# Filler products on TensorE between the last whole expert rows and ahead of the last three

**Profiler page.** How to read it: one execution, slowest core, us unless ns; L and a number is a source line. 1 busy time by engine, 2 the same in 40 slices (tenths; PEclk the granted TensorE clock), 3 DMA queues, 4 the chain that set the end, 5 groups by cost and what they waited for, 6 DMA issues and landing times.

```text
span 377.1 us, 4404 instructions; the slowest of 8 cores (371.7 to 377.1 us)
## 1 busy us (share of the span) xinstructions
PE 276.4 (73%) x1468; PEld 170.6 (45%) x1468; DVE 243.4 (65%) x570; ACT 147.5 (39%) x372; POOL 104.5 (28%) x107
## 2 busy tenths in 40 slices
PE   6787999999999989955558685097653546666554
PEld 2665557567686666855434232063221322222222
DVE  2779688678999789790996345953439734443443
ACT  1632223599367532212464324242322522222233
POOL 2000000233594000163166444054431263250000
PEclk9998999999989999995888579889755675555556
DMA  7999999999993999999999999999999999999970
GB/s 185 350 339 324 341 323 313 317 326 344 329 324 116 312 279 352 318 330 332 328 335 326 332 335 332 330 332 327 335 339 328 333 333 336 337 338 332 328 268 29
DMA packets 18329, 117.53 MB, mean 312 GB/s; under 512 B 2178, under 2 KB 2178, under 8 KB 6530
## 3 DMA queue, kind: packets, MB, share of 16 engines
q0 software_dynamic: 9648, 67.11, 52.9%
q1 hardware_dynamic: 8514, 50.08, 41.0%
q10 hardware_dynamic: 146, 0.07, 0.1%
HBM read 117.00 MB, written 0.26 MB: 311 GB/s over the span
## 4 chain that ended last, share of the span: by engine, by line
DMA 42%; PE 30%; DVE 13%; issue 7%; ACT 3%; POOL 2%; SPq 1%; POOLq 0%; another core or an unknown queue 0%; DVEq 0%; ACTq 0%
DMA ring<-in_experts,expert 15%; DMA ring<-in_experts,half_row 8%; DMA ring_more<-in_experts,expert 7%; DMA ada_early<-in_ada 6%; PE bank L1586 4%; PE bank L1226 4%; PE bank L1227 3%; PE bank L1228 3%; DMA wa_raw<-in_w_a 3%; DMA wqo_raw<-in_w_qo 3%; PE bank L1424 2%; PE bank L1544 2%; PE bank L1295 2%; DVE dot_junk L1194 1%; DVE ada_raw L821 1%
## 5 line engine op out<-in xcount | busy, mean ns | idle before, releaser
L1586 PE MATMUL bank<-ring,diag 128*64 128x256 f32 x352 | 67.3, 527 | 46.7 <-ACT diag L790 41.9
L1194 DVE CUSTOM_DVE_ANT_0 dot_junk<-ring,h_tok 128x1024 f32<-128x1024 f32 x44 | 53.2, 1225 | 51.0 <-DMA ring<-in_experts,expert 48.1
L541 POOL DMA_INDIRECT ring<-in_experts,expert x41 | 47.1, 1149 | 96.6 <-PE bank L1586 50.6
L1586 PEld LDWEIGHTS bank<-ring,diag 128*64 128x64 f32 x352 | 35.3, 185 | 82.6 <-issue 79.2
L1586 PE MATMUL bank<-ring_more,diag 128*64 128x256 f32 x160 | 33.9, 557 | 27.2 <-ACT diag L790 25.7
L786 ACT ACTIVATE gelu<-dots 128x1 f32<-128x1 f32 x64 | 12.8, 200 | 90.6 <-DVE dots L1194 88.8
L1194 DVE CUSTOM_DVE_ANT_0 dot_junk<-ring_more,h_tok 128x1024 f32<-128x1024 f32 x20 | 24.2, 1224 | 28.0 <-DMA ring_more<-in_experts,expert 27.8
L1586 PEld LDWEIGHTS bank<-ring_more,diag 128*64 128x64 f32 x160 | 16.1, 192 | 45.5 <-issue 44.7
L541 POOL DMA_INDIRECT ring_more<-in_experts,expert x20 | 21.5, 1075 | 40.5 <-PE bank L1586 31.5
L506 POOL TENSOR_TENSOR wv_lo<-wv_raw,wv_hi 128x512 fp32r<-128x512 f32 x5 | 6.3, 1277 | 77.2 <-ACT wv_hi L593 68.8
L790 ACT ACTIVATE diag<-half_sum,coef 128x64 f32<-128x64 f32 x64 | 22.3, 348 | 11.6 <-PE bank L1586 9.7
(11 more groups left out here) (293 smaller groups left out, 510.9 us busy)
## 6 DMA issues: line engine op xcount, KB each, us to landing
ada_raw<-in_ada SPq DMA_DIRECT2D x8, 1024.0 KB, 16.7
wa_raw<-in_w_a SPq DMA_DIRECT2D x8, 896.0 KB, 12.4
ada_early<-in_ada SPq DMA_DIRECT2D x6, 1024.0 KB, 17.3
wqo_raw<-in_w_qo SPq DMA_DIRECT2D x8, 512.0 KB, 11.3
wout<-in_wout SPq DMA_DIRECT2D x4, 1024.0 KB, 13.5
wq<-in_wq SPq DMA_DIRECT2D x4, 1024.0 KB, 10.8
wg<-in_g SPq DMA_DIRECT2D x4, 1024.0 KB
x<-in_x SPq DMA_DIRECT2D x4, 512.0 KB, 8.9
```

The costliest lines, as they stand in the source:

```text
L541: pool.indirect_dma_start(out=ring_slot(n), out_offset=None, in_=experts, in_offset=bass.IndirectOffsetOnAxis(ap=expert[:, pair, k:k + 1], ...
L1194: V.tensor_tensor_reduce(out=dot_junk[:, n % 2, :], in0=ring_slot(n)[:, 0:D], in1=h2_tok[:, :], scale=1.0, scalar=0.0, op0=ALU.mult, op1=A ...
L1586: ins = mm(y_bank[k][below(half), 0:D // 4], diag[:, n % 2, :], v[:, c], start=(n == 0), stop=(n == SLOTS - 1))
```

**Starting point.**

| | core 6 (slowest) | core 7 | core 3 |
|---|---|---|---|
| span, us | 377.1 | 375.4 | 374.2 |
| mean granted TensorE clock | 0.811 | 0.833 | 0.818 |

**Reference program.**

```python
# h: (tokens, 1024); eb: 8 heads x 16 experts = 128 indices per token; gb: their gates
a = einsum('nd,nkd->nk', xb, u_tab[eb])
y = einsum('nk,nkd->nd', gb * gelu(a), v_tab[eb])
x = x + g2 * y
out = rmsnorm(x, final_g)
```

**Change tried.**

`fill(n)` issues n products of the constant matrix `ones` with a quarter of a resident weight tile into `end_bank[1]`, whose earlier contents have been read by then; nothing reads the results. One follows each of rows 55 to 59, and five follow row 60, the last whole one, ahead of the waits for row 61.

```diff
+            def fill(n):
+
+                for _ in range(n):
+                    mm(end_bank[1][:, 0:256], ones[:, :], wg2[:, 0, 0:256], start=True, stop=True)
+
             for n in range(SLOTS):
...
                 add_experts(n)
+                if WHOLE - 6 <= n < WHOLE:
+                    fill(1 if n < WHOLE - 1 else 5)
```

**Outcome.** Run time stayed within half a per cent, down by 0.4%.

| | before | after |
|---|---|---|
| median of 20 runs each, us | 378.91 | 377.63 |
| ratio of after to before, 95% interval | | 0.996 (0.9942 to 0.9978) |
| profiled execution: time; span of the slowest core, us | 379.04; 377.1 | 377.59; 375.7 |
| mean granted clock over the 8 cores | 0.811 to 0.833 | 0.834 to 0.843 |

The kernel became faster by 0.4% (1.5 us of 378.9; the interval reaches from 0.8 to 2.2 us). One profile further down, that of nine fillers, is read on cores 0 to 3 only, because two cores of the other die ran at a lower clock in that execution.

What follows compares the result with a forecast made beforehand. The kernel's end waits for gathered rows, not TensorE; only the stretch behind their landing can shrink. +0.4 overrun less 2.4 gained, some 0.2 us either way by the clock's moment: about -1.8 us, 376.9 us, range 376.0 to 378.1.

Steps and rivals of the forecast that it cites:

- the products behind the first landing: Kernel end: gathers land regardless of TensorE; only the stretch behind, 4.55 us of row products in the wait chain, can change.
- The gain of 2.4 us: Last three rows: 5.21 us at the low clock, about 2.8 us warm, so at most 2.4 us can be won.
- The overrun of 0.4 us: Behind row 60: five low-clock fillers take 4.2 us, to 366.7, 0.5 us past the landing at 366.19; +0.4 in the sum.
- the clock's moment: Fillers before the last rows: when the high clock comes, within the fillers at the latest, shifts the sum some 0.2 us.
- The loss of the clock: Clock rises at row 57, falls back; slow fillers, rows 0.5 to 1 us late and still 5.2: 379.5 us; slower 0.05.

Runs made afterwards that it cites:

- nine fillers: The change with nine filler products behind row 60 instead of five, against the kernel before: ratio 0.9964 (0.9948 to 0.9981).
- second series: The changed kernel as it stands, run again beside the runs with nine filler products behind row 60, against the kernel before: ratio 0.9947 (0.9928 to 0.9966).

**Why the prediction was right.**

**The main cause.** TensorE runs the last three rows of experts (61 to 63) at its high clock, where they ran at the low one: on the slowest core 3.60 us instead of 5.21, on the mean of eight cores 4.06 instead of 4.83 in one profile and 3.58 in another. They stand directly ahead of the final norm, so the kernel ends earlier: by 1.5 us (ratio 0.996, 0.9942 to 0.9978), and in a second series by 2.0 us (0.9947, 0.9928 to 0.9966). The evidence that it is the clock: with fillers of one element in the same places the granted clock stayed at 0.50 on most cores, the three rows took 4.88 us, and the kernel took as long as before (ratio 0.9996, 0.9962 to 1.003). The times alone resolve about 1 us each way, so that these rows are the source of the gain rests on the traces, with which the times agree. The Trainium skill says in "TensorE: Matmul & The Clock Gate", section "What's actually happening": the slow state is the default, and activity releases it. The trace agrees: 0.50 up to 350 us, 1.00 from 352 us, after rows and fillers had filled most of the gaps.

**What bounds the place.** The prediction said that the gathered rows arrive when they do and that only the products behind the first landing can be shortened. That held: row 61 starts at 363.3 us on the mean of the eight cores before and at 364.0 us after, so in these two profiles nothing was gained in the transfers. It starts anywhere from 360.4 to 366.3 us on the eight cores of the kernel after, a spread larger than the gain; that it started at 366.19 us on the slowest core before and at 366.33 us on the slowest after is luck, and makes the two easy to compare.

**The gain of 2.4 us: the largest term, and it came out at 1.6.** The prediction took 5.21 us at the low clock less about 2.8 us at the high one. The 2.8 us is right as TensorE's own time: with the v waits of rows 62 and 63 taken away, seven of eight cores needed 2.81 us. What it left out is that the v halves of the last three rows are gathered one by one, and that rows 62 and 63 each wait for their own, 1.26 us behind the one before. At the low clock a row is due every 1.62 us ((5.21 - 1.98) / 2) and the landings are hidden; at the high clock one would be due every 0.87 us ((2.81 - 1.08) / 2), and the landings show. The three rows thus take 2 x 1.26 + 1.08 = 3.60 us, and 0.8 us of the 2.4 is not to be had. The spacing is that of the slowest DMA engine, which has eight packets of 4 KB for each half, 155 ns apart: 1.24 us. The Trainium skill says in "DMA: Bandwidth & Descriptors", section "Why a DMA increments its semaphore by 16 and not by 1", that the engines of a transfer finish independently and that the semaphore counts them all. The trace agrees: ahead of the last landing the DMA share is 0.07, one engine of sixteen on this core.

**The overrun of 0.4 us did not happen.** The prediction let the five fillers run at the low clock, 4.2 us, past the landing. With the single fillers behind rows 55 to 59 the clock was high by row 58 on every core, sooner than the prediction had it; the five behind row 60 took 2.42 us and ended early. It does happen when the singles are left out: the five then took 2.94 to 4.62 us and row 61 followed them without idle time. So the two errors had opposite signs on the slowest core, and that the total came close is in part luck: -2.4 + 0.4 with 0.2 for the clock's moment gave -1.8, and the rows say -1.6 and no overrun.

**A term that the prediction did not have.** Of the 1.6 us that the rows won on the slowest core 0.24 us did not reach the end. From the start of row 61 to the first product of the final norm the time fell from 6.19 to 4.82 us, by 1.37 us, because the other engines had handled more of the finished sums beside TensorE's slow products (0.98 us of idle time ahead of the norm's product before, 1.22 after). The spans of the two slowest cores differ by 1.4 us.

**The loss of the clock, named as the way to a slower kernel, is real but partial.** The prediction feared an early rise, a fall, and then slow fillers and slow rows. The early rise came on every core; five slow fillers behind row 60 came on none. In the first profile of the changed kernel three of eight cores lost the clock inside the last rows and took 4.7 to 4.8 us for them, and another ran rows 59 and 60 partly at the low clock; none of them took longer for the three rows than the 5.39 us that one core took before. In the second profile no core lost it there. With only the single fillers behind rows 55 to 59 and none in the wait behind row 60, all eight took 4.1 to 5.4 us. That is the use of the five: they carry the clock across the wait.

**What stays open.** Whether the singles add anything to the five. From the start of row 60 to the end of row 63 the kernel with the five alone took 8.49 us on average, the whole change 8.96 and 8.08, and the timed ratios (0.9979 for the five alone, 0.9978 for the singles alone, with intervals of about 0.0025 each way) don't part them. Nor do they part the singles alone from the change (0.996), though the singles shortened the three rows by only 0.15 us on the mean (4.68 against 4.83): whether a part of the gain comes from before row 61 is not shown. It is not shown either what decides between losing and keeping the clock after some 2 us of idle: one core lost it after 1.78 us, another kept it after 2.02 us. The Trainium skill says in "TensorE: Matmul & The Clock Gate", section "What's actually happening", that the point of a change varies from run to run. The traces agree: on core 4 the clock rose just before 352 us in one profile of the changed kernel and near 348.6 us in the other.

**What to carry to other kernels.**

Where TensorE has a short burst behind a long wait and the burst ends the kernel, read the granted clock of the burst first; if it is 0.50, filler products in the wait can give the difference; here the three rows took 5.39 us wholly at the low clock and 2.81 us at the high one with their data there. Then ask what the faster burst will meet: here each row had a landing of its own, which had been hidden at the low clock and took back a third of what the clock gave. Put the fillers into the wait itself; activity that stops well ahead of the burst raised the clock and did not keep it.

**What the runs showed of the hardware.**

- The last transfers drain through few DMA engines. On the slowest core of the changed kernel it was one: for about 1.5 us the DMA share was 0.04 to 0.07 at 16 to 29 GB/s, and its last eight packets of 4 KB came 155 ns apart; on cores 2, 3, 5 and 6 two or more were still at work. The rows that wait for three gathers of 512 KB each, issued one behind the other, start 1.23 to 1.34 us apart on most cores.
- Products of 1 element are not free: a filler of one element took 0.46 us of its five's 2.30 us at the low clock and 0.26 us of 1.28 us at the high one (five products of 256 elements took 2.42 us there), and ten of them did not raise the clock ahead of the last rows on seven of eight cores.
- In the last rows of the changed kernel, which the eight cores reach within 6 us of each other, a row at the high clock took 1.08 us, as a row of the kernel before did on core 6 at 304 us. The Trainium skill, in "TensorE: Matmul & The Clock Gate", section "Seeing it yourself", speaks of a limiter at 13/16 of the clock once three cores of a die run dense products; the granted clock in this stretch was 0.50 or 1.00 and showed no third level. Earlier in the kernel the third level does appear: in the profile of nine fillers core 6, one of the two slow cores, was granted 0.81 from 120 to 160 us, with TensorE busy for 39.60 of the 40 us. But all eight cores of the kernel before, busy for 37.72 to 38.20 us of the same stretch, were granted 1.00 throughout: at this load the rule did not hold here, and the measurement decides.
